# A depthwise convolution shared out anew between TensorE, VectorE and GpSimd

**Profile.** The page is one execution under the profiler, slowest core; times in us unless marked ns, Lnnn a source line. Parts: engine busy times, 40 slices in busy tenths (PEclk is TensorE's granted clock), DMA queues, the critical chain, the costliest instruction groups (busy, mean ns, idle before and its releaser), DMA issues.

```text
span 1594.1 us, 23421 instructions
## 1 busy us (share of the span) xinstructions
PE 1520.7 (95%) x8432; PEld 1282.6 (80%) x8432; DVE 1199.2 (75%) x1189; ACT 979.8 (61%) x988; POOL 19.6 (1%) x22
## 2 busy tenths in 40 slices
PE   5979879999999889999999999999999999999996
PEld 3758779999887878888888888888888888888885
DVE  2537454444798568889889889888888987988896
ACT  2336343442547357777776777777777776777773
POOL 0110000000000000000000000000000000000000
PEclk9989989999999869999999999999999999999999
DMA  9755476765844419999999999999999998999993
GB/s 367 268 217 191 153 265 213 236 197 174 302 174 159 139 61 367 366 343 352 368 339 355 365 368 331 368 368 334 364 372 326 368 371 290 368 366 334 364 368 136
DMA packets 319312, 468.84 MB, mean 294 GB/s; under 512 B 11504, under 2 KB 271744, under 8 KB 313104
## 3 DMA queue, kind: packets, MB, share of 16 engines
q1 hardware_dynamic: 318032, 464.83, 84.8%
q10 hardware_dynamic: 864, 2.03, 0.3%
q0 software_dynamic: 352, 1.13, 0.2%
HBM read 466.81 MB, written 1.13 MB: 294 GB/s over the span
## 4 chain that ended last, share of the span: by engine, by line
PE 83%; DMA 6%; issue 4%; DVE 4%; ACT 2%; SPq 0%; POOL 0%; ACTq 0%; DVEq 0%; POOLq 0%
PE bank L1491 18%; PE bank L1493 18%; PE bank L1492 18%; PE bank L1497 5%; PE bank L1498 5%; PE bank L1499 5%; DMA raw<-moe_gu 3%; PE bank L1508 2%; PE bank L1935 2%; DMA raw<-ada_w 2%; PE bank L1825 2%; PE bank L1963 1%; PE bank L1777 1%; PE bank L1778 1%; PE bank L1779 1%
## 5 line engine op out<-in xcount | busy, mean ns | idle before, releaser
L1387 DVE TENSOR_TENSOR low<-raw,high 128x2048 fp32r<-128x2048 f32 x333 | 757.0, 2290 | 115.1 <-ACT high L782 107.4
L782 ACT ACTIVATE high<-raw 128x2048 fp32r<-128x2048 f32 x333 | 635.8, 1920 | 182.6 <-DMA raw<-moe_gu 112.9
L1491 PE MATMUL bank<-high,hidH 128*128 128x512 f32 x896 | 351.2, 392 | 0.7 <-issue 0.7
L1493 PE MATMUL bank<-high,hidL 128*128 128x512 f32 x896 | 350.1, 391 | 0.0
L1492 PE MATMUL bank<-low,hidH 128*128 128x512 f32 x896 | 349.6, 390 | 0.0
L1497 PE MATMUL bank<-hidH,high 128*128 128x256 f32 x736 | 215.7, 293 | 22.9 <-DVE act L1189 10.5
L1498 PE MATMUL bank<-hidL,high 128*128 128x256 f32 x736 | 212.1, 288 | 0.0
L1499 PE MATMUL bank<-hidH,low 128*128 128x256 f32 x736 | 211.9, 288 | 0.0
L1491 PEld LDWEIGHTS bank<-high,hidH 128*128 128x128 f32 x896 | 168.8, 188 | 35.5 <-issue 0.9
L1493 PEld LDWEIGHTS bank<-high,hidL 128*128 128x128 f32 x896 | 168.8, 188 | 35.3
L1492 PEld LDWEIGHTS bank<-low,hidH 128*128 128x128 f32 x896 | 168.9, 189 | 34.7
(11 more groups left out here) (221 smaller groups left out, 1355.5 us busy)
## 6 DMA issues: line engine op xcount, KB each, us to landing
raw<-moe_gu SPq DMA_DIRECT2D x448, 512.0 KB, 5.4
raw<-moe_down SPq DMA_DIRECT2D x112, 1024.0 KB, 6.5
raw<-ada_w SPq DMA_DIRECT2D x48, 1024.0 KB, 6.1
raw<-ffn_gu SPq DMA_DIRECT2D x44, 512.0 KB, 4.9
raw<-ffn_down SPq DMA_DIRECT2D x11, 1024.0 KB, 7.1
raw<-w_in SPq DMA_DIRECT2D x8, 1024.0 KB, 11.3
raw<-conv_pw SPq DMA_DIRECT2D x16, 512.0 KB, 6.0
raw<-w_o SPq DMA_DIRECT2D x4, 1024.0 KB, 6.9
```

Source lines behind the costliest of these rows:

```text
L782: a.activation(high[:, m % SPLITS, :], raw[:, n % RAWS, :], ACT.Copy).then_inc(S("high_ready"), 1)
L1387: v.tensor_tensor(low[:, n % RAWS, :], raw[:, n % RAWS, :], high[:, m % SPLITS, :].bitcast(F32), ALU.subtract).then_inc(S("low_ready"), 1)
L1491: pe.matmul(out, xh, wh, start=start, stop=False)
L1493: return pe.matmul(out, xl, wh, start=False, stop=stop)
```

**Timings so far.**

| | us |
|---|---|
| time, median of 3 | 1608.53 (1605.01 to 1620.0) |
| profiled execution, its own time | 1595.92 |
| its span in the trace | 1594.1 |
| TensorE busy | 1520.7 (95%) |
| VectorE busy | 1199.2 (75%) |
| ScalarE busy | 979.8 (61%) |
| GpSimd busy | 19.6 (1%) |
| HBM read | 466.81 MB, 294 GB/s over the span |

**Computes.**

```python
def _conformer_conv(h, p):
    z = h @ p["w_pw1"] + p["b_pw1"]
    a, g = jnp.split(z, 2, axis=-1)
    u = a * jax.nn.sigmoid(g)
    u = lax.conv_general_dilated(          # depthwise, CONF_KERNEL = 31 taps
        u, p["w_dw"][:, None, :], window_strides=(1,),
        padding=((CONF_KERNEL // 2, CONF_KERNEL // 2),),
        dimension_numbers=('NWC', 'WIO', 'NWC'),
        feature_group_count=u.shape[-1]) + p["b_dw"]
    u = jax.nn.silu(_layernorm(u, p["ln_g"], p["ln_b"]))
    return u @ p["w_pw2"] + p["b_pw2"]
```

**Change tried.** Tiles 0 and 1 stay with VectorE as they were. The running sums of tiles 2 and 3 are kept in PSUM (`bank`), the last tap writing to SBUF. Tile 4 goes to GpSimd, in two instructions for a tap, after VectorE's tiles 0 and 1 are done. Of tile 5, taps 0 to 15 are VectorE's, taps 16 to 30 TensorE's, and VectorE adds the two sums. Tiles 6 and 7 stay with TensorE. The LayerNorm sums take tile 4 first.

```diff
-DVE_TILES = 5
+EARLY_TILES, PSUM_TILES, POOL_TILES = (0, 1), (2, 3), (4,)
+SHARED, SHARED_TAPS = 5, 16
+PE_TAPS = [(SHARED, j) for j in range(SHARED_TAPS, TAPS)] + [(k, j) for k in (6, 7) for j in range(TAPS)]
+PE_END = {k: sum(1 for t in PE_TAPS if t[0] <= k) for k in (SHARED, 6, 7)}
...
+        pool_tap = sb("pool_tap", [P, TILES, P])
...
         @block.gpsimd
+            def conv_taps(ks, j0, j1):
+                for j in range(j0, j1):
+                    for k in ks:
+                        dst = hid4[:, k, :, :]
+                        src = uT[:, k, :, j:j + P]
+                        w = taps[:, j * KT + k:j * KT + k + 1]
+                        if j == 0:
+                            b = COLS["dw_b"][0] + k
+                            st.do(pool.tensor_scalar(dst, src, w, par[:, b:b + 1], ALU.mult, ALU.add), "pool_part")
+                        else:
+                            st.do(pool.tensor_scalar(pool_tap[:, :, :], src, w, None, ALU.mult), "pool_tap")
+                            st.do(pool.tensor_tensor(dst, dst, pool_tap[:, :, :], ALU.add), "pool_part")
...
+            pool.wait_ge(S("pool_turn"), 1)
+            pool.wait_ge(S("glu_ready"), 5)
+            conv_taps(POOL_TILES, 0, TAPS)
             b0 = COLS["pw2_b"][0]
             pool.wait_ge(S("ada_out"), 10)
...
         @block.scalar
-            for k in range(DVE_TILES, KT):
-                for j in range(TAPS):
...
-                if k > DVE_TILES:
-                    conv_out(k - 1)
-                    named("pw2", 0, k - DVE_TILES - 1)
-            conv_out(KT - 1)
+            for i, (k, j) in enumerate(PE_TAPS):
+                if i >= DIAGS:
+                    a.wait_ge(S("tap_used"), i - DIAGS + 1)
+                st.mark(a.activation(diag[:, i % DIAGS, :], ident, ACT.Copy,
+                                     scale=taps[:, j * KT + k:j * KT + k + 1]), "diag_ready")
+                if i + 1 == PE_END[6]:
+                    conv_out(6)
+                    named("pw2", 0, 0)
+            conv_out(7)
+            named("pw2", 0, 1)
...
         @block.vector
+            shared = bank[:, 3, 0:TOK].rearrange("p (t n) -> p t n", t=TILES)
             def conv_taps(ks, j0, j1):
...
+                        dst = shared if k == SHARED and j < SHARED_TAPS - 1 else dst
...
+                            part = shared if k == SHARED else dst
+                            st.mark(v.scalar_tensor_tensor(dst, src, w, part, ALU.mult, ALU.add), "conv_part")
+            def conv_taps_in_psum(j0, j1):
+                for j in range(j0, j1):
+                    for i, k in enumerate(PSUM_TILES):
+                        part = bank[:, 2 + i // 2, (i % 2) * TOK:(i % 2 + 1) * TOK].rearrange("p (t n) -> p t n", t=TILES)
+                        dst = hid4[:, k, :, :] if j == TAPS - 1 else part
...
+                            v.wait_ge(S("conv_part"), st.n["conv_part"] + 1 - len(PSUM_TILES))
+                            st.mark(v.scalar_tensor_tensor(dst, src, w, part, ALU.mult, ALU.add), "conv_part")
...
             conv_taps((0, 1), 26, TAPS)
-            rest = tuple(range(2, DVE_TILES))
-            conv_taps(rest, 0, 8)
+            st.mark(v.memset(small[:, 8:9], 0.0), "pool_turn")
+            conv_taps_in_psum(0, 8)
             rows_out(4)
-            conv_taps(rest, 8, 11)
+            conv_taps_in_psum(8, 11)
             mod_out(4)
-            conv_taps(rest, 11, 25)
+            conv_taps_in_psum(11, TAPS)
+            conv_taps((SHARED,), 0, SHARED_TAPS)
+            v.wait_ge(S("tap_used"), PE_END[SHARED])
+            v.wait_ge(S("conv_part"), st.n["conv_part"])
+            st.mark(v.tensor_tensor(hid[:, SHARED, :], hid[:, SHARED, :], bank[:, 0, 0:TOK], ALU.add), "conv_part")
             named("pw2", 0, 0)
-            conv_taps(rest, 25, TAPS)
             named("pw2", 0, 1)
...
         @block.tensor
+            def conv_taps(i0, i1):
+                for i in range(i0, i1):
+                    k, j = PE_TAPS[i]
+                    b = 0 if k == SHARED else 4 + k % 2
+                    first = SHARED_TAPS if k == SHARED else 0
+                    if j == first:
+                        pe.wait_ge(S("glu_ready"), KT)
+                    pe.wait_ge(S("diag_ready"), i + 1)
...
-            pe.wait_ge(S("conv_part"), DVE_TILES * TAPS)
-            ln_sums(tuple(range(DVE_TILES)), True, False)
-            pe.wait_ge(S("conv_pe_ready"), KT - DVE_TILES)
-            st.mark(ln_sums(tuple(range(DVE_TILES, KT)), False, True), "ln_sum")
+            pe.wait_ge(S("pool_part"), len(POOL_TILES) * TAPS)
+            ln_sums(POOL_TILES, True, False)
+            pe.wait_ge(S("conv_pe_ready"), 2)
+            ln_sums((6, 7), False, False)
+            pe.wait_ge(S("conv_part"), (len(EARLY_TILES) + len(PSUM_TILES)) * TAPS + SHARED_TAPS + 1)
+            st.mark(ln_sums(EARLY_TILES + PSUM_TILES + (SHARED,), False, True), "ln_sum")
```

More of the change, by code:

```diff
@@ L697, in conv_out @@
             def conv_out(k):
-                a.wait_ge(S("tap_used"), (k - DVE_TILES + 1) * TAPS)
+                a.wait_ge(S("tap_used"), PE_END[k])
                 b = COLS["dw_b"][0] + k
@@ L1232, in conv_taps @@
                             v.wait_ge(S("conv_part"), st.n["conv_part"] + 1 - len(ks))
-                            st.mark(v.scalar_tensor_tensor(dst, src, w, dst, ALU.mult, ALU.add), "conv_part")
+                            part = shared if k == SHARED else dst
[5 more added lines that the diff above has]
+                        dst = hid4[:, k, :, :] if j == TAPS - 1 else part
+                        src = uT[:, k, :, j:j + P]
+                        w = taps[:, j * KT + k:j * KT + k + 1]
+                        if j == 0:
+                            b = COLS["dw_b"][0] + k
+                            st.mark(v.tensor_scalar(dst, src, w, par[:, b:b + 1], ALU.mult, ALU.add), "conv_part")
+                        else:
+                            v.wait_ge(S("conv_part"), st.n["conv_part"] + 1 - len(PSUM_TILES))
+                            st.mark(v.scalar_tensor_tensor(dst, src, w, part, ALU.mult, ALU.add), "conv_part")
             named("pw1", "a", 1)
@@ L1814, in _ @@
                     ada_piece(4, 4 + u)
[L1816 to L1823, removed]
+            def conv_taps(i0, i1):
[5 more added lines that the diff above has]
+                        pe.wait_ge(S("glu_ready"), KT)
                     pe.wait_ge(S("diag_ready"), i + 1)
-                    st.mark(pe.matmul(bank[:, 4 + k % 2, 0:TOK].rearrange("p (t n) -> p t n", t=TILES),
-                                      diag[:, i % DIAGS, :], uT[:, k, :, j:j + P], start=j == 0, stop=j == TAPS - 1),
-                            "tap_used")
+                    st.mark(pe.matmul(bank[:, b, 0:TOK].rearrange("p (t n) -> p t n", t=TILES),
+                                      diag[:, i % DIAGS, :], uT[:, k, :, j:j + P], start=j == first,
+                                      stop=j == TAPS - 1), "tap_used")
             def ln_sums(ks, first, last):
@@ L1834, in ln_sums @@
                 return ins
-            cuts = [(k, j) for k in range(DVE_TILES, KT) for j in range(0, TAPS, 6)]
-            for i, (k, j) in enumerate(cuts):
-                conv_taps(k, j, min(j + 6, TAPS))
+            for i, i0 in enumerate(range(0, len(PE_TAPS), 6)):
+                conv_taps(i0, min(i0 + 6, len(PE_TAPS)))
                 if i == 5:
```

**Effect.** The kernel now needs 0.64% more time.

The changed kernel takes 1615.66 us (median of 20 runs, 1603.23 to 1623.19) against 1607.12 us for the kernel before in the same comparison (20 runs, 1593.7 to 1620.0). The ratio is 1.0064, 95% interval 1.004 to 1.0089: slower by 10.3 us (6.4 to 14.3), within the 1% that was forecast.

The account below looks back on a forecast made before the run. The prediction took GpSimd's 54 us branch to end the convolution last; sums starting about 9 us later plus 1 or 2 us of lower clock gave 1608.5 + 11 = about 1619 us, range 1603 to 1640 us.

Parts of the forecast that it names:

- TensorE's and VectorE's branches would be shorter: Convolution: TensorE loses 16 taps, 7.0 us, starts about 0.5 us later, ends near 503 us; VectorE ends near 500 us.
- GpSimd would end last: Convolution: GpSimd's new branch, 61 dependent instructions from about 464 us, ends near 518 us, behind TensorE and VectorE.
- the branch was put at 54 us: GpSimd's tile in the convolution: 30 x 0.98 + 31 x 0.79 = 54 us, gaps of 0.09 us included.
- a straight line: GpSimd's additions: 0.89 us for 256 elements, from 0.51 us for 16 and 3.71 us for 2048.
- One multiplication was put at 0.7 us: GpSimd's tile: an estimated 0.7 us for each of 31 multiplications with one input.
- these stops: During GpSimd's branch: two VectorE splits with both inputs in SBUF may stop GpSimd for a few us.
- A lower clock may add 1 or 2 us: LayerNorm sums after TensorE's idle time: a lower clock may add 1 or 2 us to the 9 us later start.
- all of it: From the LayerNorm sums to the kernel's end: the whole delay, 11 us, was expected at the end.
- nothing behind the sums waits on data: Kernel behind the LayerNorm sums: nothing there is waiting on data, so the 11 us was expected at the end.
- The total of about +11 us: Whole kernel: 1608.5 + 11 = about 1619 us, no change within 1%, chance 0.64.
- The rival: Convolution: 78 VectorE taps of 0.4 us in line with GpSimd's 54 us, end near 549 us; over 1% slower had 0.33.

**Why the prediction was right in its direction, and where its sum was off.**

The main cause: GpSimd's one channel tile became the branch that ends last, and everything waits for it. It took 58.5 us in 61 serial instructions; TensorE, done with its taps, stood idle for 18.05 us before the LayerNorm sums. With GpSimd's tile cut to one tap the loss disappeared (ratio 0.9976, 0.995 to 1.0002, against 1.0064, 1.004 to 1.0089, for the change), and with that tile on VectorE it all but did (1.0008, 0.9976 to 1.004).

- That TensorE's and VectorE's branches would be shorter was right in direction. They were put 39 and 36 us behind VectorE's last tap of tiles 0 and 1; measured were 40.6 and 37.7. TensorE's 1.6 us more lie in a stall of 2.74 us that the prediction overlooked: ScalarE's copy of tile 6 and a weight split now stand between two diagonals, behind a wait for TensorE's last tap of that tile.
- That GpSimd would end last was right. The step that failed is a term of the sum: the branch was put at 54 us and took 58.5 us. One addition was put at 0.89 us by a straight line and took 0.72. The line's lower end was an addition of 16 elements that took 0.51 us beside VectorE's taps in SBUF; beside taps in PSUM, with 30 of GpSimd's taps left out, the same addition took 0.22 us. One multiplication was put at 0.7 us, because it has a single input, which no row of the kernel before showed, and took 0.92. Together a tap is 1.83 us with its gaps instead of 1.77, which is 2 us over the tile. Two additions that met VectorE's weight splits took 2.19 and 2.25 us, 3.0 us more. The prediction named these stops and left them out of its sum.
- "A lower clock may add 1 or 2 us" was too small: the 16 sum matmuls took 6.64 us behind TensorE's idle time, against 3.62 us before, and 5.84 us in a second trace of the change. The granted clock was 0.55 while the 6.64 us ran and 0.62 during the 5.84 us, against 1.00 before: it had fallen from the higher level (2.4 GHz) to the lower (1.2 GHz) for most of that time, after TensorE had stood still.
- So the sums ended 15.6 to 16.5 us late in two traces, where the prediction has 11. That "all of it" reaches the end missed slightly: up to the routing 1.4 us came back. What is left, some 14 to 15 us, lies at or just beyond the upper edge of the measured 10.3 us (6.4 to 14.3). Over five traces of kernels with this split (the change twice, GpSimd with one tap, its tile on VectorE, the sums in SBUF) the local shift and the shift of the end rise together, from -2.1 and -3.8 us to +18.5 and +17.4 us. Why 4 us seem to be missing is open: the experts' part alone differs by 12.4 us between two executions of the same kernel. The premise that nothing behind the sums waits on data wasn't quite so either: in the kernel before, waits for expert weights are 4.4% of the chain from the routing to the end. The total of about +11 us came out so close partly because too small a local delay was forecast and more of it was passed on than the timing shows.
- The rival, that VectorE's taps would be stopped by GpSimd even with their sums in PSUM (about 1648 us), didn't happen: 38 taps took 14.98 us, 0.394 us each, and exactly as long with 30 of GpSimd's 31 taps left out. With the sums put into SBUF the median tap rose from 0.484 to 0.694 us, and the kernel was 1.09% slower than before. The Trainium skill, SBUF — State Buffer, section "Who interferes with whom", says that a VectorE instruction with two SBUF inputs contends with a GpSimd instruction that reads SBUF, and one with at most one such input, outside the two-port modes, doesn't; these two measurements agree with it. They also show who pays: short taps of VectorE waited for GpSimd, and GpSimd waited for VectorE's 2.3 us splits.

**What to carry to other kernels.**

A branch moved to an idle engine is worth only what the slowest branch then is: cost it as instructions in series, with the gap behind each, on the new engine, and compare its end with the end of the others. Here a tap that is one instruction of 0.39 us on VectorE is two on GpSimd, 1.83 us. Putting a running sum into PSUM does free VectorE from GpSimd, but what else VectorE does in that time, here the weight splits from SBUF, must be counted too, and so must the clock that TensorE loses while it waits. Ask first what there is to win: even with 30 of GpSimd's taps left out, the LayerNorm sums ended only 2.1 us earlier than in the kernel before.

**What was not expected of the hardware.**

GpSimd's multiplication by a per-partition factor, with one tensor input, took 0.922 us for 128x256 elements, and its addition of two tensors 0.725 us; the first tap, which multiplies by one per-partition factor and adds another, took 0.55 us on the same kind of slice. Why the plain multiplication is the slower one isn't shown. The Trainium skill, GPSIMD Engine Reference, section "Elementwise — side-by-side cycle accounting", gives 2.6 cycles an element for the addition of two tensors and, in "Engine selection", calls one-input operations roughly line-rate; the order of the two was the other way round here, and the measurement decides.

With VectorE's sums in SBUF, a single multiplication of GpSimd lasted 4.96 us while VectorE made two weight splits back to back (4.89 us): GpSimd didn't get in between them.
